# Output products in tile order with all slabs resident, per-tile tail, and the last expert slot loaded from the expert block

**Trace summary.** How to read it: one execution, slowest core, us unless ns; L and a number is a source line. 1 busy time by engine, 2 the same in 40 slices (tenths; PEclk the granted TensorE clock), 3 DMA queues, 4 the chain that set the end, 5 groups by cost and what they waited for, 6 DMA issues and landing times. The chain is left out here.

```text
span 2815.1 us, 41404 instructions
## 1 busy us (share of the span) xinstructions
PE 2350.5 (83%) x18063; PEld 1189.9 (42%) x18063; DVE 790.8 (28%) x1613; ACT 525.6 (19%) x1102; POOL 326.2 (12%) x486
## 2 busy tenths in 40 slices
PE   7999985769588887888859968999986998778887
PEld 3333444544343333333324446888873332222222
DVE  2005517550311111110153025667632111001001
ACT  2001214740200000000030024444421000000001
POOL 0000000720100000000032006354410000000000
PEclk9999998789899999999979978999987999999999
DMA  7656210312489999999941234223218999999997
GB/s 289 255 214 235 72 52 1 110 67 80 173 351 424 424 424 424 424 424 424 424 151 59 72 136 74 55 47 73 41 37 355 413 424 424 424 424 424 424 424 309
DMA packets 204804, 709.31 MB, mean 252 GB/s; under 512 B 90460, under 2 KB 125076, under 8 KB 148432
## 3 DMA queue, kind: packets, MB, share of 16 engines
q1 hardware_dynamic: 204096, 706.45, 64.5%
q10 hardware_dynamic: 528, 0.22, 0.0%
HBM read 689.49 MB, written 17.12 MB: 251 GB/s over the span
## 5 line engine op out<-in xcount | busy, mean ns | idle before, releaser
L1646 PE MATMUL bank<-moe_w,moe_xT 128*64 128x512 f32 (+3 forms) x2568 | 527.8, 561 | 142.5 <-DMA moe_w<-in_exp_w 142.5
L1646 PEld LDWEIGHTS bank<-moe_w,moe_xT 128*32 128x32 f32 (+1 forms) x2568 | 165.3, 123 | 503.1 <-issue 340.9
L1673 PE MATMUL bank<-moe_w,moe_hidT 128*32 128x512 f32 (+1 forms) x1166 | 270.3, 594 | 12.5 <-ACT moe_hidT L1714 9.2
L1744 DVE TENSOR_TENSOR moe_silu<-bank,moe_silu 64x512 f32<-64x512 f32 (+3 forms) x96 | 61.9, 644 | 696.5 <-ACT moe_silu L1707 696.5
L1707 ACT ACTIVATE moe_silu<-bank 64x512 f32<-64x512 f32 (+3 forms) x96 | 53.1, 553 | 986.7 <-PE bank L1646 986.7
L1787 POOL TENSOR_TENSOR moe_xn<-moe_xn,moe_w 128x1024 f32<-128x1024 f32 x6 | 18.1, 3013 | 1348.7 <-ACT moe_w L1723 1348.7
L1757 DVE COPY moe_rows<-bank 32x512 f32<-32x512 f32 x96 | 65.9, 686 | 372.0 <-PE bank L1673 371.2
L504 PE MATMUL bank<-w_slab,mixT 128*128 128x512 f32 x384 | 167.9, 595 | 1.2 <-PE bank L504 1.2
L1673 PEld LDWEIGHTS bank<-moe_w,moe_hidT 128*32 128x32 f32 (+1 forms) x1166 | 87.6, 122 | 171.4 <-issue 158.6
L1907 PE MATMUL bank<-mixture,rw_slab 128*128 128x512 f32 (+1 forms) x384 | 143.6, 527 | 4.5 <-PE bank L1907 3.8
L501 PE MATMUL bank<-mixT,w_slab 128*128 128x512 f32 x320 | 144.8, 607 | 2.5 <-DVE mixT L571 2.5
(11 more groups left out here) (488 smaller groups left out, 3062.9 us busy)
## 6 DMA issues: line engine op xcount, KB each, us to landing
moe_w<-in_exp_w SPq DMA_DIRECT2D x320, 1408.0 KB, 28.5
x_res<-in_exp_w SPq DMA_DIRECT2D x64, 1408.0 KB, 35.1
o_gate<-in_ada_w SPq DMA_DIRECT2D x27, 1024.0 KB, 6.4
w_slab<-in_ab_w_in SPq DMA_DIRECT2D x22, 1024.0 KB, 9.7
z_gate<-in_ada_w SPq DMA_DIRECT2D x13, 1024.0 KB, 6.4
mixT<-ss_rows SPq DMA_DIRECT2D x32, 256.0 KB, 3.3
wo_slab<-in_ab_w_out SPq DMA_DIRECT2D x16, 512.0 KB, 3.6
x_inv_and_t<-x_blocks SPq DMA_DIRECT2D x32, 256.0 KB, 5.1
```

What stands on the lines that cost most here:

```text
L1646: mm = pe.matmul(g.ps[k][64 * m:64 * m + M, 0:hi - lo], xg[:, i % 2, j, c, :], w[:, (2 * m + r) * FF + lo:(2 * m + r) * FF + hi], start=(c ...
L1673: mm = pe.matmul(g.ps[5 + m][64 * m:64 * m + M, :], hidt[:, c, :], w[:, at:at + 512], start=(c == 0), stop=(c == FC - 1))
L1744: ins = dve.tensor_tensor(hid[:, lo:hi], g.ps[k][64:64 + M, 0:hi - lo], hid[:, lo:hi], ALU.mult)
```

**Starting point.**

| what | value |
|---|---|
| time, median of 3 runs | 2811.81 us (2808.21 to 2813.1) |
| profiled execution | 2816.82 us, span 2815.1 us |
| PE busy | 2350.5 us (83%) |
| DVE / ACT / POOL busy | 790.8 / 525.6 / 326.2 us |
| HBM traffic | 251 GB/s over the span, 424 GB/s in the slices of the experts |
| granted clock, 615 to 728 us (output product, layer 0) | 0.98 |
| granted clock, 728 to 745 us (its tail) | 0.65, no matmul |
| DMA share, 745 to 830 us | 0.88 |
| DMA share, 830 to 870 us | 1.01 |

**Task.**

```python
# layer 0: mixer_ab (mLSTM heads and SSD heads, joined to width 2048); layer 1: mixer_rwkv (width 1024)
o_c, o_l = mixer(h_c, h_l)                       # ends in  y @ w_out
x = x + mod_l[2] * rmsnorm(o_l, ng[1])           # the tail of the output product
x = channel_sublayer(x, mod_l, ...)              # x + mod[5] * rmsnorm(ec_moe(h), ng[3])
if not last:                                     # the context rows end with layer 0
    ctx = ctx + mod_c[2] * rmsnorm(o_c, ng[1])
    ctx = channel_sublayer(ctx, mod_c, ...)

def ec_moe(h, router_w, w1, w3, w2):             # 16 experts, 32 rows of each segment per expert
    affinity = softmax(h @ router_w)
    gate, idx = top_k(affinity.T, 2 * n // 16)
    xg = h[idx]
    out = ((silu(xg @ w1) * (xg @ w3)) @ w2) * gate
    return scatter_add(out, idx)
```

**Patch.** The output stage takes tiles as the outer loop and slabs as the inner one; all 16 slabs of layer 0 get a place of their own, slab 0 of them in the free part of the residual buffer, loaded at the end of the state-space stage's list of transfers. The slab loads are issued ahead of the gain and the modulation columns. The tail runs once per tile; of the two additions of a tile one is on GpSimd, the other on VectorE. In both layers, the waits for the stored residual and the load of the last expert slot go from the routing block to the head of the expert block.

```diff
 def stage_ssd(g, wo):
                     sp.dma_start(acb(u), rows[r:r + 1, :].broadcast_to([P, T])).then_inc(s_bc[u % RING], 16)
+                wo.begin(sp)
...
 class Tail:
     def scalar(self, act):
         g, t0 = self.g, self.t0
-        for t in range(t0, NT):
-            act.wait_ge(self.s_ready, t - t0 + 1)
+        for n, t in enumerate(range(t0, NT)):
+            act.wait_ge(self.s_ready, n + 1)
             for h in range(2):
...
+                g.act.join(act)
+                g.act.do(act.activation(self.tmp[:, 2, :], g.ps[2 * n + h][:, :], ACT.Square, accum_out=self.ssq[:, 0, 2 * t + h:2 * t + h + 1]))
+            g.act.join(act)
+            act.activation(self.ssq[:, 3, t:t + 1], self.ssq[:, 0, 2 * t:2 * t + 1], ACT.Copy).then_inc(self.s_sq, 1)
+            act.wait_ge(self.s_sum, n + 1)
+            act.activation(self.ssq[:, 2, t:t + 1], self.ssq[:, 1, t:t + 1], ACT.Sqrt, bias=g.eps[:, 0:1], scale=1.0 / D).then_inc(self.s_root, 1)
     def vector(self, dve):
...
+        for n, t in enumerate(range(t0, NT)):
+            dve.wait_ge(self.s_sq, n + 1)
+            dve.tensor_tensor(self.ssq[:, 1, t:t + 1], self.ssq[:, 0, 2 * t:2 * t + 1], self.ssq[:, 0, 2 * t + 1:2 * t + 2], ALU.add).then_inc(self.s_sum, 1)
+            dve.wait_ge(self.s_root, n + 1)
+            g.dve.step(dve, dve.reciprocal(self.ssq[:, 3, 4 + t:5 + t], self.ssq[:, 2, t:t + 1]))
+            if n:
+                dve.wait_ge(self.s_added, n)
+                dve.wait_ge(self.s_self, n)
             for h in range(2):
...
+                dve.scalar_tensor_tensor(self.tmp[:, h, :], g.ps[2 * n + h][:, :], self.ssq[:, 3, 4 + t:5 + t],
                                          self.gain[:, 1 if t < 2 else 0, 512 * h:512 * h + 512], ALU.mult, ALU.mult).then_inc(self.s_tmp, 1)
+            dve.wait_ge(self.s_tmp, 2 * n + 2)
+            dve.tensor_tensor(x(t, 1), self.tmp[:, 1, :], x(t, 1), ALU.add).then_inc(self.s_self, 1)
     def gpsimd(self, pool):
...
+        for n, t in enumerate(range(self.t0, NT)):
+            x = self.g.x[:, t, 0:512]
+            pool.wait_ge(self.s_tmp, 2 * n + 1)
+            pool.tensor_tensor(x, self.tmp[:, 0, :], x, ALU.add).then_inc(self.s_added, 1)
...
 def stage_out(g, layer, wo, src, t0, experts=None):
             def _(sp):
+                for k in range(wo.begun, kc):
+                    wo.load(sp, k)
                 tail.load(sp)
...
-                for k in range(wo.begun, kc):
-                    if k >= RING:
-                        sp.wait_ge(s_used, k - RING + 1)
-                    wo.load(sp, k)
                 if experts is not None:
                     experts.begin(sp)
...
-                for k in range(kc):
-                    pe.wait_ge(s_w[k % RING], 16 * (k // RING + 1))
-                    for t in range(t0, NT):
+                for n, t in enumerate(range(t0, NT)):
+                    for k in range(kc):
+                        if n == 0:
+                            pe.wait_ge(s_w[k], 16)
                         for h in range(2):
+                            mm = pe.matmul(g.ps[2 * n + h][:, :], src[:, k, t * P:(t + 1) * P], wo.slabs[k][:, 512 * h:512 * h + 512],
                                            start=(k == 0), stop=(k == kc - 1))
+                    mm.then_inc(tail.s_ready, 1)
...
 def stage_moe(g, layer, t0, experts, out=None):      # routing block, SyncE
                 sp.dma_start(kept, g.x[:, t0:NT, :]).then_inc(s_kept, 16)
-                sp.wait_ge(s_sq, nt)
-                sp.wait_ge(s_xn, nt)
-                sp.wait_ge(s_kept, 16)
-                unit_in(sp, XSLOT)
...                                                   # expert block, SyncE
+                sp.wait_ge(s_sq, nt)
+                sp.wait_ge(s_xn, nt)
+                sp.wait_ge(s_kept, 16)
+                unit_in(sp, XSLOT)
                 for u in range(NS, UNITS):
                     sp.wait_ge(s_used, u - NS + 1)
                     unit_in(sp, u)
...
-        stage_ssd(g)
-        stage_out(g, 0, OutWeights(g, g.a["ab_w_out"][0], 16, 4), g.mixT, 0)
+        wo = OutWeights(g, g.a["ab_w_out"][0], 16, 16, g.xbuf[:, NT * D:NT * D + D])
+        stage_ssd(g, wo)
+        stage_out(g, 0, wo, g.mixT, 0)
```

More of the change, by code:

```diff
@@ L924, in _, with stage_ssd @@
                     mm.then_inc(s_tp, 1)
-def stage_ssd(g):
+def stage_ssd(g, wo):
     nc, a = g.nc, g.a
@@ L1219, with __init__ @@
 class Tail:
-    def __init__(self, g, ctx, layer, which, t0, tmp=None, gain=None):
+    def __init__(self, g, ctx, layer, which, t0):
         self.g, self.layer, self.which, self.t0 = g, layer, which, t0
         sb = lambda name, shape: g.place(ctx, name, shape)
-        self.gain = gain if gain is not None else sb("tail_gain", [P, 2, D])
-        self.tmp = sb("tail_tmp", [P, 2, 512]) if tmp is None else tmp
+        self.gain = sb("tail_gain", [P, 1 if t0 else 2, D])
+        self.tmp = sb("tail_tmp", [P, 3, 512])
         self.ssq = sb("tail_ssq", [P, 4, 8])
-        (self.s_gain, self.s_ready, self.s_sq, self.s_sum, self.s_root, self.s_tmp, self.s_add) = (g.sem("tail_" + n) for n in (
-            "gain_loaded", "product_ready", "squared", "summed", "root", "scaled", "added"))
+        (self.s_gain, self.s_ready, self.s_sq, self.s_sum, self.s_root, self.s_tmp, self.s_added, self.s_self) = (g.sem("tail_" + n) for n in (
+            "gain_loaded", "product_ready", "squared", "summed", "root", "scaled", "added", "added_vector"))
     def load(self, eng):
@@ L1250, in scalar @@
-        act.wait_ge(self.s_sum, 1)
-        act.activation(self.ssq[:, 2, t0:NT], self.ssq[:, 1, t0:NT], ACT.Sqrt, bias=g.eps[:, 0:1], scale=1.0 / D).then_inc(self.s_root, 1)
+                g.act.join(act)
+                g.act.do(act.activation(self.tmp[:, 2, :], g.ps[2 * n + h][:, :], ACT.Square, accum_out=self.ssq[:, 0, 2 * t + h:2 * t + h + 1]))
+            g.act.join(act)
+            act.activation(self.ssq[:, 3, t:t + 1], self.ssq[:, 0, 2 * t:2 * t + 1], ACT.Copy).then_inc(self.s_sq, 1)
@@ L1259, in vector @@
-        g.dve.step(dve, dve.reciprocal(self.ssq[:, 3, t0:NT], self.ssq[:, 2, t0:NT]))
-        dve.wait_ge(self.s_gain, 16 * (1 if t0 else 2))
-        n = 0
-        for t in range(t0, NT):
+        x = lambda t, h: g.x[:, t, 512 * h:512 * h + 512]
+        dve.wait_ge(self.s_gain, 16 * (1 if t0 else 2))
+        for n, t in enumerate(range(t0, NT)):
[6 more added lines that the diff above has]
+                dve.wait_ge(self.s_self, n)
@@ L1263, in vector @@
             for h in range(2):
-                if n >= 2:
-                    dve.wait_ge(self.s_add, n - 1)
-                dve.scalar_tensor_tensor(self.tmp[:, n % 2, :], g.ps[2 * (t - t0) + h][:, :], self.ssq[:, 3, t:t + 1],
+                dve.scalar_tensor_tensor(self.tmp[:, h, :], g.ps[2 * n + h][:, :], self.ssq[:, 3, 4 + t:5 + t],
                                          self.gain[:, 1 if t < 2 else 0, 512 * h:512 * h + 512], ALU.mult, ALU.mult).then_inc(self.s_tmp, 1)
-                n += 1
+            dve.wait_ge(self.s_tmp, 2 * n + 2)
@@ L1340, in stage_out @@
     nc = g.nc
-    kc, RING, s_w = wo.kc, wo.slots, wo.s_w
+    kc, s_w = wo.kc, wo.s_w
     with ExitStack() as ctx:
@@ L1344, in stage_out @@
         tail = Tail(g, ctx, layer, 2, t0)
-        s_used, s_modc = g.sem("wo_used"), g.sem("moe_mod_cols")
+        s_modc = g.sem("moe_mod_cols")
         with nc.Block() as block:
@@ L1362, in _ @@
             def _(pe):
-                for k in range(kc):
-                    pe.wait_ge(s_w[k % RING], 16 * (k // RING + 1))
-                    for t in range(t0, NT):
+                for n, t in enumerate(range(t0, NT)):
+                    for k in range(kc):
+                        if n == 0:
+                            pe.wait_ge(s_w[k], 16)
                         for h in range(2):
-                            mm = pe.matmul(g.ps[2 * (t - t0) + h][:, :], src[:, k, t * P:(t + 1) * P], wo.slabs[k % RING][:, 512 * h:512 * h + 512],
+                            mm = pe.matmul(g.ps[2 * n + h][:, :], src[:, k, t * P:(t + 1) * P], wo.slabs[k][:, 512 * h:512 * h + 512],
                                            start=(k == 0), stop=(k == kc - 1))
-                        if k == kc - 1 and t < NT - 1:
-                            mm.then_inc(tail.s_ready, 1)
-                    mm.then_inc(tail.s_ready if k == kc - 1 else s_used, 1)
+                    mm.then_inc(tail.s_ready, 1)
             @block.scalar
```

**Forecast.** Weight transfers at 424 GB/s were taken to bound both expert stages, so time saved ahead of them reaches the end. Gains of 6.5 + 8.5 + 2.5 + 5.7 = 23 us gave 2789 us, range 2781 to 2798.

**After the run.** The kernel now needs 1.0% less time.

The changed kernel takes 2780.64 us (median of 4 runs, 2779.9 to 2780.89), against 2810.01 us for the kernel before in the same rounds (4 runs, 2803.04 to 2813.1): ratio 0.9896, 95% interval 0.9882 to 0.9911, so 29 us less. The profiled execution has a span of 2777.8 us.

What follows compares the result with a forecast made beforehand.

Steps and rivals of the forecast that it cites:

- Output product of layer 0: Start of layer 0's output stage: PE starts near 607.8 instead of 615.06, less about 1 us starving around slab 1; gain 6.5 us.
- Tail of layer 0: After layer 0's last product: with three tiles finished beside the products, the end moves from 741.0 to 732.5; gain 8.5 us.
- Routing of layer 0: Layer 0's routing block: without SyncE's wait for the stored residual, the first refill's data starts earlier; gain about 5.7 us.
- Layer 1: Layer 1's output stage: tail 3.6 us shorter, minus about 1 us of PE waiting for slabs; gain 2.5 us.
- The strongest way to a slower kernel: Both layers: PE stalls per slab at low clock, layer 1's refills delayed; ends near 2818 us; chance of slower 0.02.

**Why the time fell by 29 us where 23 were forecast.**

The main cause, as forecast, is that three idle stretches ahead of the bandwidth-bound expert stages were removed: in layer 0, 8.15 us in which PE waited for the first slab and then ran at half clock, 7.97 us of tail after the last product, and 6.97 us in which a barrier waited for a store; in layer 1 another 3.8 us. These sum to 26.9 us by the profiles, and reach the end one for one, since the experts stream at 424 GB/s: from the first refill to the final scaling of layer 0 both kernels take the same time (640.99 and 640.91 us; 640.7 to 641.8 over eight profiled executions). The step of the forecast that failed is its sum, too small by 3.9 us: it left out that the old start of the output product ran at half clock (2.5 us), it took off 1 us in the routing that was not lost, and it put the hand-over to the experts in layer 1 at nothing (1.4 us).

- **Output product of layer 0: forecast 6.5 us, measured 8.15.** The forecast took the first slab's wait off the start, charged about 1 us for a stall at slab 1, and kept PE's 112.87 us of products as they were. PE did start at once, but the stall was 1.79 us, so that these two gave 5.65 us: PE began 0.05 us into the stage and not 7.49, and then lost 1.79. The step that failed is the last: those 112.87 us held a start at half clock. After 9.87 us of idling the granted clock was 0.50 (1.2 GHz) from 615 to 619 us; with the slab loaded ahead PE idled 2.4 and 1.8 us, the clock stayed at 1.00 (2.4 GHz), and the products alone took 2.5 us less. With the old start restored under the new tile order the stretch was 120.33 us, and PE's first four instructions took 3.78 us, not 1.96. The Trainium skill (TensorE: Matmul & The Clock Gate, "What's actually happening") says that the array's clock is gated by how busy PE has been recently, 1.2 GHz idle and 2.4 GHz busy; both levels are in these traces, as the 0.50 and 1.00 just given.
- **Tail of layer 0: forecast 8.5 us, measured 7.97.** The mechanism was right. The size was off by VectorE's addition, put at 0.7 us: it took 1.20 us beside GpSimd's, and ended 0.55 us after it. In the state-space stage of the kernel before, the same form came twelve times: it took 1.49 to 1.72 us in the seven cases that started while a GpSimd instruction ran, and 0.69 us in the five where none ran, or one with 0.03 us left. With the old tail restored the stretch went back from 6.75 to 14.79 us, and the products beside the tail took no longer with it than without it (112.25 and 112.14 us).
- **Routing of layer 0: forecast 5.7 us, measured 6.97.** The mechanism was right: SyncE stood in the block on the store of the residual, which took 33.2 us to land behind 11.5 MB of weights, so that PE came into the expert block 8.1 us after VectorE's end, and not 0.5 us after it. Putting the load back cost 6.6 us of this stretch; moving it alone in the kernel before won 7.25 us of the whole and 8.8 us of this stretch. Issuing the store ahead of the weights let the expert block start 0.5 us after VectorE's end with the load still inside, which rules out the load's place as the cause (that kernel lost 2 to 3 us elsewhere, as the router's weights now came late). The forecast put the first refill 44.3 us after the start of the routing, and it came at 44.07. What it had wrong is the 1 us taken off for queueing behind the last slot's transfer: the stretch behind the first refill grew no longer. One reason may be that before the change there was a second gap in the transfers, near 802 us, where the second refill waited for PE too; no run separates that. The size itself is known to 1 or 2 us: with the same hand-over the stretch was 42.28 to 44.07 us over five executions. Part of this is PE's clock: the first 16 logit matmuls took 3.08 us in the slowest of the five, where the granted clock was 0.50 until 732 us, and 1.91 us in the same kernel's second profile.
- **Layer 1: forecast 2.5 us, measured 3.8.** The tail gave 3.14 us where 3.6 were forecast. The products lost 0.35 us, not about 1. The hand-over to the experts was 1.44 us shorter, which was not forecast. It was 32.7 to 33.4 us in all six executions with the new product order, also with the slot's load put back (32.83), the old tail (32.70) or the old order of loads (33.36), and 34.5 and 34.8 us in the two with the old one. The traces place it in PE's clock. In the kernel before PE resumed at 2151.06 us, was granted 0.50 up to 2155 us and 0.60 up to 2157, and took 7.8 us for its transposes and 32 logit matmuls. In the changed kernel it resumed at 2114.74, was granted 0.98 from 2118 us, and took 7.0 us. The first products of the expert block show the same (9.05 and 8.39 us up to the first refill). Why the clock rose sooner stays open.
- **The strongest way to a slower kernel** was a first tile stalled at each slab, at the low clock, in both layers. There was one wait of 1.79 us in layer 0 at a granted clock of 1.00, and none in layer 1. In layer 1 the low clock was there before and after, since it was granted 0.50 already in the 7 to 8 us ahead of the stage.
- **What remains.** The forecast of 2789 us is 23 us below the 2811.81 us of before. The sum was 3.9 us too small, which gives 2784.9 us, still inside the range. In the rounds of the result the kernel before took 2810.01 us, 1.8 us less, and the two medians stand 2.5 us further apart than the touched stretches explain; together that is 2780.64 us. So the terms were wrong by 3.9 us, and by themselves would have left the time inside the range; the rest carried it past the edge, and looks like chance. In a second set of runs the changed kernel took 2782.74 us, inside the range, with 27.2 us between the medians and 28.2 us in the touched stretches. The rest lies in code that the change doesn't touch: the stretch up to the output stage of layer 0 ran from 602.56 to 607.57 us and the RWKV mixer from 667.36 to 674.66 us over eight profiled executions. The range had no room for that on the lower side, once the sum itself was 4 us too small.

**What to carry to other kernels.**

Where a stage is bound by a stream of transfers, look at what is ahead of its first refill, and at each engine's last wait ahead of a barrier: a queue engine that waits for a store behind megabytes of loads holds all the others, and the wait can stand behind the barrier at no cost. When a wait of PE is taken away, read the granted clock in the stretch behind it as well: here 2.5 of 8.15 us were in the matmuls that followed the wait, and went with it. Cut both traces at the same events and compare stretch by stretch, and compare each median with that of the kernel before in the same rounds, which itself moved by 4 us between sets of runs; here that gave the terms to a few tenths of a microsecond where the medians of whole runs moved by several.

**What the runs showed of the hardware that was not expected.**

- An addition of two 128x512 float32 operands in SBUF took VectorE 1.20 us while a GpSimd addition ran beside it for 0.65 us, and ended 0.55 us after GpSimd's. In the state-space stage of the kernel before the same form took 1.49 to 1.72 us in the seven cases that started while a GpSimd instruction ran, and ended 0.54 or 0.55 us after it in the five of them where the trace shows that instruction's end by itself. In the five other cases it took 0.69 us: none ran at its start, or one with 0.03 us left. Every case fits a VectorE addition that waits for the GpSimd instruction already running; no run takes GpSimd away from the tail to test it there. GpSimd's own addition took 1.26 us, against 9.81 / 8 = 1.23 us in the tail before.
- A 64 KB load of router weights, issued right behind a 2 MB store, held PE for 1.95 us while PE was at a granted clock of 0.50. The clock then stayed at 0.50 until about 738 us, and the next group of 16 logit matmuls took 3.62 us, where the same group took 1.91 to 3.08 us in the seven other executions.
- Four runs of one kernel differed by up to 10.3 us (the changed kernel with the load put back, 2786.3 to 2796.6). Over eight profiled executions, stretches of unchanged code spread by 5.0 us (up to the output stage of layer 0) and 7.3 us (the RWKV mixer).
